# Keeping the low parts of 20 weight units in DRAM instead of computing them again for each token block

## The diff under test

In the first block each of the 20 units of B and x is split as before, and SyncE then stores its low part to a scratch tensor in DRAM. In the other three blocks the raw unit is loaded into the slot of w_hi, where ScalarE rounds it in place, and the low part is loaded from the scratch into the slot of w_lo; GpSimd has nothing to do for these 60 units. A load into a slot also waits for the store out of it.

```diff
+def kept(stage):
+    return stage[0] == "project" and stage[1] == 0
+def again(stage):
+    return stage[0] == "project" and stage[1] > 0 and stage[3] != "C"
...
+        w_again = [sb(f"w_again{s}", [P, UW], at=w_at + (s - RING) * UW * 4) for s in range(RING)]
...
+        lo_dram = nc.dram_tensor("lo_scratch", (len(KEPT), P, UW), F32).ap()
...
                     k = UNIT[stage]
+                    s = k % RING
                     if k >= RING:
                         sp.wait_ge(unit_done.sem, unit_done.at(*UNITS[k - RING]))
-                    sp.dma_start(w_raw[k % RING][:], units[UNIT_ROW[unit_key(stage)]])\
-                        .then_inc(w_loaded[k % RING], 16)
+                        if kept(UNITS[k - RING]):
+                            sp.wait_ge(lo_kept[s].sem, lo_kept[s].at(*UNITS[k - RING]))
+                    row = UNIT_ROW[unit_key(stage)]
+                    if again(stage):
+                        sp.dma_start(w_again[s][:], units[row]).then_inc(w_loaded[s], 16)
+                        sp.dma_start(w_lo[s][:].bitcast(F32), lo_dram[row]).then_inc(lo_loaded[s].sem, 16)
+                    else:
+                        sp.dma_start(w_raw[s][:], units[row]).then_inc(w_loaded[s], 16)
+                    j = k - (RING - 1)
+                    if j >= 0 and kept(UNITS[j]):
+                        s = j % RING
+                        sp.wait_ge(w_ready.sem, w_ready.at(*UNITS[j]))
+                        sp.dma_start(lo_dram[UNIT_ROW[unit_key(UNITS[j])]], w_lo[s][:].bitcast(F32))\
+                            .then_inc(lo_kept[s].sem, 16)
...
                 if kind == "split":          # GpSimd
                     k, = args
+                    if again(UNITS[k]):
+                        continue
...
-                    act.activation(w_hi[s][:], w_raw[s][:], ACT.Copy).then_inc(w_hi_done.sem, 1)
+                    src = w_again[s] if again(UNITS[k]) else w_raw[s]
+                    act.activation(w_hi[s][:], src[:], ACT.Copy).then_inc(w_hi_done.sem, 1)
...
             def unit(stage, n):
-                pe.wait_ge(w_ready.sem, w_ready.at(*stage))
+                if again(stage):
+                    lo = lo_loaded[UNIT[stage] % RING]
+                    pe.wait_ge(w_hi_done.sem, w_hi_done.at(*stage))
+                    pe.wait_ge(lo.sem, lo.at(*stage))
+                else:
+                    pe.wait_ge(w_ready.sem, w_ready.at(*stage))
```

More of the change, by code:

```diff
@@ L425, in build @@
         bank = [ctx.enter_context(nc.psum_tensor(f"bank{i}", [P, 512], F32)) for i in range(8)]
+        KEPT = [s for s in UNITS if kept(s)]
+        lo_dram = nc.dram_tensor("lo_scratch", (len(KEPT), P, UW), F32).ap()
         acs_dram = nc.dram_tensor("acs_scratch", (HEADS, OWN), F32).ap()
@@ L446, in build @@
         w_loaded = [semaphore(f"w_loaded{s}") for s in range(RING)]
+        lo_kept = [sig(f"lo_kept{s}", [u for u in UNITS if kept(u) and UNIT[u] % RING == s], 16) for s in range(RING)]
+        lo_loaded = [sig(f"lo_loaded{s}", [u for u in UNITS if again(u) and UNIT[u] % RING == s], 16)
+                     for s in range(RING)]
         x_in = [sig(f"x_in{c}", BLOCKS, 16) for c in range(NC)]
@@ L456, in build @@
         consts = semaphore("consts")
-        w_ready = sig("w_ready", UNITS)
+        w_ready = sig("w_ready", [u for u in UNITS if not again(u)])
         x_lo = sig("x_lo", stages("x_parts"))
```

## What the kernel has to compute

```python
h = rms_norm(x, norm_g[i])
proj = h @ w_in[i]                       # x: 2048 tokens x 1024 channels, float32
z, xbc, dt_raw, u, z_pool, g_a, g_b = jnp.split(proj, split_idx, axis=-1)
xbc = jax.nn.silu(causal_depthwise_conv(xbc, conv_w[i], conv_b[i]))
x_ssm, b_ssm, c_ssm = jnp.split(xbc, [D_INNER, D_INNER + SSM_GROUPS * D_STATE], axis=-1)
...
y_a = ssd_chunked(x_ssm, dt, a_neg, b_ssm, c_ssm)   # chunked scan, needs B and x of all earlier tokens
...
merged = jax.nn.sigmoid(g_a) * (y_a @ w_branch_a[i]) + jax.nn.sigmoid(g_b) * (y_b @ w_branch_b[i])
x = x + merged @ w_out[i]
```

## Baseline

| what | value |
|---|---|
| time, median of 3 runs | 912.39 us (912.23 to 913.96) |
| the profiled execution's own time | 912.78 us |
| its span on the slowest core | 911.0 us |
| TensorE (PE) busy | 863.5 us, 95% |
| VectorE (DVE) busy | 653.1 us, 72% |
| GpSimd (POOL) busy | 627.1 us, 69% |
| ScalarE (ACT) busy | 514.1 us, 56% |
| read from HBM / written | 113.27 MB / 1.08 MB, 126 GB/s |

### Profiler output for the unedited kernel

How to read it: one execution, slowest core, us unless ns; L and a number is a source line. 1 busy time by engine, 2 the same in 40 slices (tenths; PEclk the granted TensorE clock), 3 DMA queues, 4 the chain that set the end, 5 groups by cost and what they waited for, 6 DMA issues and landing times.

```text
span 911.0 us, 13226 instructions; the slowest of 8 cores (904.7 to 911.0 us)
## 1 busy us (share of the span) xinstructions
PE 863.5 (95%) x4732; PEld 738.1 (81%) x4732; DVE 653.1 (72%) x1074; ACT 514.1 (56%) x771; POOL 627.1 (69%) x758
## 2 busy tenths in 40 slices
PE   5899999999999999999799799989989998999994
PEld 3678888888888888888688789978888988999883
DVE  4769989879979879979598768668856834422127
ACT  6576656765656765556465464545456445454473
POOL 2547864647854657845457759857876977899994
PEclk9999999999999999999999899999999999999998
DMA  8532325522234622212623253543442344665551
GB/s 262 180 103 70 92 75 157 171 84 72 91 88 143 184 71 88 81 64 70 181 86 116 93 151 116 151 125 116 154 135 85 116 139 139 204 224 172 183 178 47
DMA packets 39377, 115.21 MB, mean 126 GB/s; under 512 B 3568, under 2 KB 12176, under 8 KB 39312
## 3 DMA queue, kind: packets, MB, share of 16 engines
q1 hardware_dynamic: 28640, 102.79, 36.2%
q10 hardware_dynamic: 10672, 11.57, 4.7%
HBM read 113.27 MB, written 1.08 MB: 126 GB/s over the span
## 4 chain that ended last, share of the span: by engine, by line
PE 81%; DVE 5%; ACT 3%; POOL 3%; issue 3%; DMA 2%; ACTq 1%; SPq 0%; DVEq 0%
PE bank L1370 24%; PE bank L1372 23%; PE bank L1371 23%; PE bank L1509 4%; POOL w_lo L690 3%; PE bank L1570 1%; PE bank L1543 1%; DMA xin<-in_x 1%; DVE sg L1343 1%; ACTq L868 1%; DMA xrows<-in_x 1%; PE bank L1463 1%; PE bank L1464 1%; PE bank L1561 1%; ACT w_hi L735 1%
## 5 line engine op out<-in xcount | busy, mean ns | idle before, releaser
L690 POOL TENSOR_TENSOR w_lo<-w_raw,w_hi 128x256 fp32r<-128x256 f32 x696 | 578.9, 865 | 241.4 <-ACT w_hi L735 241.0
L1370 PE MATMUL bank<-h_hi,w_hi 128*128 128x512 f32 (+2 forms) x920 | 337.6, 367 | 2.8 <-ACT ubuf L912 0.8
L1372 PE MATMUL bank<-h_hi,w_lo 128*128 128x512 f32 (+2 forms) x920 | 329.5, 358 | 0.0
L1371 PE MATMUL bank<-h_lo,w_hi 128*128 128x512 f32 (+2 forms) x920 | 329.0, 358 | 0.0
L735 ACT ACTIVATE w_hi<-w_raw 128x1024 fp32r<-128x1024 f32 x174 | 183.1, 1055 | 76.2 <-DMA w_raw<-in_units 61.9
L1370 PEld LDWEIGHTS bank<-h_hi,w_hi 128*128 128x128 f32 x920 | 174.9, 190 | 27.9 <-issue 1.6
L1372 PEld LDWEIGHTS bank<-h_hi,w_lo 128*128 128x128 f32 x920 | 174.4, 190 | 26.0
L1371 PEld LDWEIGHTS bank<-h_lo,w_hi 128*128 128x128 f32 x920 | 174.9, 190 | 22.6
L1130 DVE SCALAR_TENSOR_TENSOR conv_out<-cbuf,par,conv_out 128x512 f32<-128x512 f32 x160 | 140.9, 881 | 38.0 <-ACT conv_out L824 31.8
L830 ACT ACTIVATE conv_out<-conv_out,par 128x512 f32<-128x512 f32 x80 | 57.8, 723 | 108.4 <-DVE conv_out L1134 108.0
L1134 DVE SCALAR_TENSOR_TENSOR conv_out<-cbuf,par,conv_out 128x512 f32<-128x512 f32 x80 | 86.5, 1081 | 0.7
(11 more groups left out here) (234 smaller groups left out, 1234.4 us busy)
## 6 DMA issues: line engine op xcount, KB each, us to landing
w_raw<-in_units SPq DMA_DIRECT2D x174, 512.0 KB, 3.8
xch<-in_x_channels SPq DMA_DIRECT2D x12, 512.0 KB, 8.8
xrows<-in_x ACTq DMA_DIRECT2D x12, 512.0 KB, 5.4
m<-acs_scratch ACTq DMA_DIRECT2D x8, 512.0 KB, 9.3
xin<-in_x SPq DMA_DIRECT2D x4, 512.0 KB, 7.4
mx_raw<-in_w_mix ACTq DMA_DIRECT2D x4, 256.0 KB, 4.0
x<-in_x SPq DMA_DIRECT2D x1, 1024.0 KB, 8.0
out<-y_out SPq DMA_DIRECT2D x2, 512.0 KB, 2.9
```

Source lines behind the costliest of these rows:

```text
L690: last = pool.tensor_tensor(w_lo[s][:, part], w_raw[s][:, part], w_hi[s][:, part].bitcast(F32), ALU.subtract)
L1370: pe.matmul(dst, lh, rh, start=start, stop=False)
L1371: pe.matmul(dst, lh, rl, start=False, stop=False)
L1372: return pe.matmul(dst, ll, rh, start=False, stop=stop)
```

## A guess before measuring

The prediction took TensorE to set the pace, with GpSimd's splits nearly all off the path. It summed 912.4 - 1.5 + 3 + 0.3 = 914.2 us and predicted 914.0 us, range 908.0 to 920.0.

## Timing with the edit

The edit saved 0.86% of the run time.

The kernel takes 905.45 us (median of 6 runs) against 912.69 us for the kernel before (6 runs). The ratio is 0.9914, with a 95% interval of 0.9894 to 0.9933: the change makes it faster by 0.9%. The cores agree less than before: the profiled execution has spans of 901.3, 892.0, 892.0, 895.7, 895.7, 897.4, 892.5 and 900.4 us, where the kernel before had 904.7 to 911.0 us.

The account below looks back on a forecast made before the run.

Parts of the forecast that it names:

- TensorE sets the pace: Where the change acts, TensorE was taken as the limit: busy all 50.00 us between 250 and 300 us.
- a gain of 1 us: Over the whole kernel, removing GpSimd's splits for 60 units (208 us, nearly all off the path) was to save 1 us.
- VectorE perhaps running a little freer in the fourth block: In the fourth block, VectorE perhaps running a little freer was to save another 0.5 us.
- later loads in the fourth block: In the fourth block, extra 512 KB loads delay ScalarE's copies that free TensorE's banks, costing about 3 us.
- the starts of the second and fourth block: Where TensorE waits 5.6 us for ScalarE behind other DMAs, extra stores and loads were to cost 0.3 us.
- blocks two and three should not move: In blocks two and three, 3.8 us loads issued four units ahead fit within TensorE's longer units, so no change.
- strongest way to the other side: Fourth block: freed GpSimd halves 5.1 us of TensorE idle, 2.4 us of low-part waits saved: 907.5 us; faster had chance 0.24.
- forecast of slower: Whole kernel: 914.0 us against 912.4 us, with chances of 0.43 slower, 0.33 the same and 0.24 faster.

## Looking back

### Why the prediction was wrong

The main cause of the measured gain (905.45 us for 912.69 us) is VectorE, which GpSimd's splits had slowed, and not GpSimd's own place in the chain. Before, VectorE's instructions with two inputs in SBUF were held up whenever GpSimd was subtracting: a conv step of 128x512 took 1.197 us beside GpSimd and 0.750 us alone. The change takes 206 us of GpSimd's subtractions away, and VectorE's busy time fell from 653.1 to 587.5 us with the same instructions. It counts where TensorE waits for VectorE, above all before the products of the pooling branch, whose low part pl_lo comes out of a chain of short VectorE operations: three such waits fell from 10.2 to 4.6 us in the mean of the eight cores.

Two runs separate VectorE's speed from GpSimd's queue. With subtractions of no use put back into GpSimd for the same 60 units, the kernel took as long as before (924.8 us against 924.19 us on that chip, ratio 1.0013, 0.9989 to 1.0037), and the three waits took 8.9 us on cores 4 to 7. With fills in their place, which keep GpSimd as busy but read nothing, the conv step stayed at 752 ns, the three waits at 4.2 us and the mean span of cores 4 to 7 at 897.1 us, against 907.5 us with subtractions and 910.8 us for the kernel before. The Trainium skill states the rule, in "SBUF — State Buffer", section "Who interferes with whom": a VectorE instruction with two SBUF inputs contends with a GpSimd instruction that reads SBUF, not with one that only writes it. These runs agree on both halves, and an operation with one input in PSUM agrees too (683 ns before, 689 ns after).

Point by point:

- The prediction held that TensorE sets the pace and that removing GpSimd's work is nearly all off the path, because TensorE waits only 2.4 us for a low part of the weights. The number was right and it stayed: 2.5 us after. The step that failed is the one from there to a gain of 1 us. A direct wait for GpSimd is not the only way in which GpSimd costs time.
- It gave 0.5 us for VectorE perhaps running a little freer in the fourth block. This is the term that was mis-sized. The fourth block and what follows, up to the last low part of the pooling branch, shrank by 12.3 us in the mean of the cores (331.6 to 319.3 us). About two thirds of it was idle time of TensorE (17.6 to 9.5 us in the mean of the cores), and the rest the clock: after waits TensorE ran for a few microseconds at 1.2 GHz, with matmuls of 0.43 us for 0.24 us, and while it was busy this cost 7.2 us before and 1.4 us after. (The two parts come to 13.9 us, somewhat more than the stretch shrank.) Not all of the 12.3 us is VectorE's: 1.8 us of the idle time went from a wait at the entry to the block, 3.6 us before and 1.8 us after, which is longer on cores where ScalarE issues DMAs for longer and which did not come back with the useless subtractions.
- It charged 3 us for later loads in the fourth block. They did not cost that. ScalarE's waits for weights did grow, from 61.9 to 87.7 us, but with all the extra loads in it the stretch took 319.6 us on cores 4 to 7, and with no extra traffic at all 319.5 us.
- It gave the starts of the second and fourth block 0.3 us, reading 5.6 us of waits for ScalarE there. Of these, 4.8 us stand at the entry to the fourth block and 0.9 us in the first block, none at the start of the second. On the cores' mean the wait at the fourth block became shorter (3.6 to 1.8 us), and what the traffic cost stood at the second.
- It held that blocks two and three should not move. In the steady part that held: TensorE is full there in both kernels, and with useless subtractions in these two blocks alone the time is the change's (ratio 0.9929 against 0.9923). The entry to the second block did move, and the prediction had not looked at the order of the queue. There each store stands behind two loads of 512 KB, and SyncE waits for that store before it issues the next loads: stores of 7.2 to 9.8 us follow one another from 132 to 170 us, where a unit lasts some 5 to 8 us, and some cores lose up to 4.8 us (61.8 us for a stretch of 57.0 us). Issued one unit sooner, the same stores leave TensorE busy for all of 150 to 250 us on the core looked at.
- Its strongest way to the other side was 907.5 us, with TensorE's idle time between 500 and 550 us halved by a freed GpSimd and 2.4 us of waits for low parts saved. The idle time was halved (5.1 to 2.7 us), but through VectorE: a queue kept full with fills gives the whole gain. The waits for low parts stayed. That the figure lies near the measured one is in part luck, as both the larger gain in the fourth block and the stall at the entry to the second are missing from it.
- The forecast of slower, 914.0 us with a range from 908.0 us, missed 905.45 us. It would have missed by more if the cores had kept together: the mean span fell by 10.5 us and the slowest core by only 6.2 us when both kernels ran side by side on one chip.

Four things stay open. First, on cores 4 to 7 the fourth-block stretch was 327.9 us with useless subtractions and 332.0 us before. Of TensorE's idle time 3.0 us of the difference lies in the wait at the entry (4.2 us before, 1.2 us with subtractions), and what shortens that wait was not found: on cores where ScalarE issues DMAs for 8.8 us it is 4.0 us before, 2.0 us with the change and 2.0 us with useless subtractions, so it is not VectorE's speed. The rest may come from the subtractions being lighter (731 ns against 865 ns) or from TensorE not needing GpSimd's result, which was not separated. Second, that run and the kernel before agree in time by their slowest cores, which were those at the lower clock. Third, with the stall at the entry to the second block removed, the slowest core was no faster, and the profile showed two of four cores losing 3.0 and 5.8 us at the entry to the fourth block against a run with no traffic; what decides this from core to core was not found. Fourth, the comparison of that run with the change itself is across chips.

### What to carry to other kernels

Before pricing the removal of work on GpSimd by who waits for GpSimd, look at what VectorE does at the same time: compare the mean of its two-input SBUF operations with their shortest ones, and with one that reads PSUM. The gain of a freed VectorE counts only in stages where TensorE has idle time, and there a wait can cost more than its own length: with each of four waits of 2.8 to 4.8 us here the clock was at its lower level for 3.4 to 6.8 us. Where a ring slot must be stored before it is loaded again, try the store ahead of the loads in its queue; here that took away the stall, though not the time of the slowest core. So look at the slowest core as well as at the mean of the cores.

### What the runs showed of the hardware that was not expected

- GpSimd fills of 128x256 (313 ns each) beside VectorE left its two-input conv step at 752 ns; subtractions of 128x256 brought the mean to 849 ns, and the kernel's own splits to 885 ns.
- The contention goes both ways: on core 6 of the kernel before, a split of 128x256 took 737 ns in the mean with no VectorE instruction beside it (179 of them) and 1029 ns beside a conv step or a subtraction into xdd_lo (187 of them).
- A store of 512 KB behind two loads of 512 KB in one queue took 7.2 to 9.8 us to land between 132 and 170 us, when the DMA engines were 0.70 busy; over the whole kernel the median store took 5.4 us.
- Identical programs on the eight cores drift further apart with the extra traffic: spans of 892.0 to 901.3 us, where the kernel before had 904.7 to 911.0 us. With no extra traffic the fastest and slowest of cores 4 to 7 were 893.0 and 897.5 us.
